# mLSTM decays of an encoder layer, formed tile by tile instead of blocks apart first

## What was changed

The two functions `decays_apart` and `decays_within` become one, `decays(h, tiles)`. For each tile and direction it forms the blocks apart and then the diagonal block. It is called for tiles 0 and 1 at o = 1 and for tiles 2 and 3 at o = 2. Before its first exponential it waits for both directions' masked rows, where `decays_apart` waited for each direction's before that direction's blocks.

```diff
-                def decays_apart(h):
+                def decays(h, tiles):
 
                     w = n * MH + h
-                    if h >= 2:
-                        act.wait_ge(num_psum, w - 1)
-                    elif h == 1:
-                        act.wait_ge(gla_done, n + 1)
-                    for d in range(2):
-                        act.wait_ge(mr_ready, 2 * w + d + 1)
-                        for i in range(SB):
+                    if 0 in tiles:
+                        if h >= 2:
+                            act.wait_ge(num_psum, w - 1)
+                        elif h == 1:
+                            act.wait_ge(gla_done, n + 1)
+                        act.wait_ge(mr_ready, 2 * w + 2)
+                    for i in tiles:
+                        for d in range(2):
                             lo, hi = ((i + 1) * P, SEQ) if d == 0 else (0, i * P)
                             if hi > lo:
                                 act.activation(Dts[h % 2][:, i, dt_cols(d, i, lo, hi)], ps[:, 4 + d, lo:hi], ACT.Exp,
                                                bias=bias(h, d, i))
-
-                def decays_within(h):
-                    for i in range(SB):
-                        for d in range(2):
                             own = slice(i * P, (i + 1) * P)
                             act.activation(Dts[h % 2][:, i, dt_cols(d, i, i * P, (i + 1) * P)], mR[:, d, own], ACT.Exp,
                                            bias=bias(h, d, i)).then_inc(dt_ready, 1)
...
-                            decays_apart(h)
+                            decays(h, (0, 1))
                             if h == 0:
                                 act.activation(EM[:], EM[:], ACT.Exp, scale=-1.0).then_inc(em_ready, 1)
                         elif o == 2:
-                            decays_within(h)
+                            decays(h, (2, 3))
```

## What the kernel has to compute

```
fcum = jnp.cumsum(fc, axis=-1)
log_d = jnp.where(mask, fcum[..., :, None] - fcum[..., None, :] + ic[..., None, :], -jnp.inf)
inter = fcum + m_st[..., None]
m_t = jnp.maximum(inter, jnp.max(log_d, axis=-1))
qk = jnp.einsum('bhtd,bhsd->bhts', qc, kc) * jnp.exp(log_d - m_t[..., None])
...
den = w_inter * jnp.einsum('bhd,bhtd->bht', n_st, qc) + jnp.sum(qk, axis=-1)
hc = num / jnp.maximum(jnp.abs(den), jnp.exp(-m_t))[..., None]
...
h_f = mlstm_direction(qh, kh, vh, gp[0], lf_f)
h_b = flip(mlstm_direction(flip(qh), flip(kh), flip(vh), flip(gp[1]), flip(lf_b)))
h = jax.nn.sigmoid(heads(o_pre)) * (h_f + h_b)
```

## Where the time went without the edit

| what | value |
|---|---|
| median of 3 runs | 2783.92 us |
| the profiled execution's own time | 2781.21 us |
| its span | 2779.4 us |
| mean granted clock of PE | 0.989 |
| PE busy | 2657.5 us, 96% |
| DVE busy | 1724.6 us, 62% |
| ACT busy | 1251.6 us, 45% |
| POOL busy | 951.3 us, 34% |
| mean HBM traffic over the span | 82 GB/s |

### Profiler output for the unedited kernel

How to read it: one execution, slowest core, us unless ns; L and a number is a source line. 1 busy time by engine, 2 the same in 40 slices (tenths; PEclk the granted TensorE clock), 3 DMA queues, 4 the chain that set the end, 5 groups by cost and what they waited for, 6 DMA issues and landing times.

```text
span 2779.4 us, 39462 instructions
## 1 busy us (share of the span) xinstructions
PE 2657.5 (96%) x16160; PEld 2195.1 (79%) x16160; DVE 1724.6 (62%) x2584; ACT 1251.6 (45%) x1905; POOL 951.3 (34%) x392
## 2 busy tenths in 40 slices
PE   6998889999999999999999999999999999999999
PEld 5777888767787889877878788987787878788887
DVE  4776756677876454367787545437787655744445
ACT  3353543564654333265564333336656533333332
POOL 2321223323223443422322344442232244444443
PEclk9999999999999999999999999999999999999999
DMA  4211133211213332211221323231121322232222
GB/s 164 76 47 39 52 111 103 76 54 62 75 61 106 99 114 100 99 61 46 76 66 56 114 99 129 85 103 50 62 69 59 99 91 91 88 127 96 99 92 83
DMA packets 71532, 234.89 MB, mean 85 GB/s; under 512 B 7720, under 2 KB 9896, under 8 KB 71224
## 3 DMA queue, kind: packets, MB, share of 16 engines
q1 hardware_dynamic: 63872, 216.83, 23.1%
q10 hardware_dynamic: 7480, 15.53, 1.8%
HBM read 220.80 MB, written 8.39 MB: 82 GB/s over the span
## 4 chain that ended last, share of the span: by engine, by line
PE 75%; DVE 14%; ACT 7%; issue 3%; DMA 1%; SPq 0%; ACTq 0%; DVEq 0%
PE ps L468 21%; PE ps L469 20%; PE ps L470 20%; PE ps L855 3%; PE ps L711 2%; PE ps L721 2%; PE ps L654 1%; DVE x L1740 1%; DVE accv L1653 1%; DVE accv L1650 1%; PE ps L766 1%; DVE prob L1790 1%; PE ps L742 1%; ACT L1102 1%; ACT prob L1204 1%
## 5 line engine op out<-in xcount | busy, mean ns | idle before, releaser
L462 POOL TENSOR_TENSOR wlo<-raw,whi 128x1024 fp32r<-128x1024 f32 x388 | 951.1, 2461 | 1806.5 <-ACT whi L977 1806.5
L468 PE MATMUL ps<-hh,wlo 128*128 128x512 f32 x1968 | 791.7, 402 | 7.4 <-issue 5.7
L469 PE MATMUL ps<-hl,whi 128*128 128x512 f32 x1968 | 771.3, 392 | 0.0
L470 PE MATMUL ps<-hh,whi 128*128 128x512 f32 x1968 | 770.9, 392 | 0.0
L977 ACT ACTIVATE whi<-raw 128x1024 fp32r<-128x1024 f32 x388 | 399.5, 1051 | 117.7 <-PE ps L470 85.2
L468 PEld LDWEIGHTS ps<-hh,wlo 128*128 128x128 f32 x1968 | 371.5, 189 | 96.4 <-issue 20.9
L470 PEld LDWEIGHTS ps<-hh,whi 128*128 128x128 f32 x1968 | 371.7, 189 | 80.1
L469 PEld LDWEIGHTS ps<-hl,whi 128*128 128x128 f32 x1968 | 372.0, 189 | 76.6 <-issue 3.6
L1740 DVE TENSOR_TENSOR x<-x,ps 128x512 f32<-128x512 f32 x352 | 238.6, 685 | 232.9 <-PE ps L470 232.1
L468 PE MATMUL ps<-acth,wlo 128*128 128x512 f32 x688 | 278.7, 405 | 19.7 <-DVE x L1740 17.2
L469 PE MATMUL ps<-actl,whi 128*128 128x512 f32 x688 | 270.0, 392 | 0.0
(11 more groups left out here) (226 smaller groups left out, 3330.8 us busy)
## 6 DMA issues: line engine op xcount, KB each, us to landing
raw<-d_w_ffn SPq DMA_DIRECT2D x264, 512.0 KB, 3.2
raw<-d_w_units SPq DMA_DIRECT2D x124, 512.0 KB, 3.3
d_x_out<-x SPq DMA_DIRECT2D x32, 256.0 KB, 4.1
x<-d_x_in ACTq DMA_DIRECT2D x2, 2048.0 KB, 11.4
x<-d_x_out ACTq DMA_DIRECT2D x2, 2048.0 KB, 14.1
x<-d_x_in SPq DMA_DIRECT2D x8, 256.0 KB, 5.7
x<-d_x_in SPq DMA_DIRECT2D x4, 512.0 KB, 4.7
mR<-d_sel ACTq DMA_DIRECT2D x4, 400.0 KB
```

Source lines behind the costliest of these rows:

```text
L462: pool.tensor_tensor(wlo[:, u % SPLIT, :, :], raw[:, u % RAW, :].rearrange("p (k c) -> p k c", k=KT), whi[:, u % SPLIT, :, :].bitcast(F32) ...
L468: pe.matmul(out, stat[1], mov[0], start=first, stop=False)
L469: pe.matmul(out, stat[0], mov[1], start=False, stop=False)
L470: return pe.matmul(out, stat[0], mov[0], start=False, stop=last)
```

## On the chip

The changed kernel takes 2784.74 us (median of 15 executions, 2782.35 to 2792.33), the kernel before, measured beside it, 2780.20 us (median of 15, 2778.69 to 2784.78). That is 4.5 us more, within the 0.2% that the prediction takes as no change (the interval reaches past it), and a small loss all the same, since the interval leaves out 1. The forecast was 2.5 us more.

A forecast was written before the change was run, and what follows sets the result against it. PE is busy nearly all the time, so only its standstills count: 1.2 us at head 0 of runs 1 to 3 plus 0.65 + 0.65 us in run 0, +2.5 us on 2783.92, gives 2786.4 us; range 2779 to 2792 us.

The forecast's parts named there:

- no change: Whole kernel: a difference within 0.2%, 5.6 us, about what a measurement can tell; chance 0.73.
- The first place's length: ACT's first group of decay exponentials: seven blocks take 2.25 us against 2.16 us for six, ending 0.09 us later.
- The rival that switches cost: ACT: alternating PSUM and SBUF blocks lose overlap, up to 1.0 us a place, 6 us more, 2792.4 us; chance 0.08.
- The wait at head 0 of runs 1 to 3: ACT waits for the second masked row, starting 0.36 us later; PE pays 0.4 us a run, 1.2 us in all.
- Heads 1 to 3 at nothing: Runs 1 to 3: ACT starts 0.6 us later but then idles, so no cost; uncovered, 5.4 us for nine heads.
- my 21 us: Sign of being right: ACT's idle time for masked rows goes from 14.1 to about 21 us.
- Run 0: Head 0: no table load hides the wait; gg's Silu, DVE's product and PE's L845 come 0.65 us later.
- Head 2: Run 0: POOL's weight splits end 1.3 us later, costing PE another 0.65 us; its wait goes from 1.85 to 2.5 us.
- The sum: Whole kernel: 1.2 + 0.65 + 0.65 = +2.5 us, without slow-clock losses; chance 0.55.
- the clock: PE: longer waits bring more half-clock stretches, 1.7 us per 3.4 us; two give +5.9 us, 2789.8 us; chance 0.17.
- The forecast time: Whole kernel: median of three runs 2783.92 + 2.5 = 2786.4 us, 0.09% more.
- The earlier tile pays: PE's L845: waits for the weighting, up to 14.1 us, and slow stretches behind them go, 2765 us or so; chance 0.06.

The follow-up runs named there:

- e1: Changed kernel, but its first exponential waits for direction 0's masked row alone, the second row awaited before direction 1's block of tile 0: 2783.77 us, ratio 1.0003 to before.
- e12: Changed kernel plus three exponentials of 256 columns, into buffers nobody reads then, before head 0's first block in each run: 2789.20 us, ratio 1.0033 to before.
- e5: Changed kernel with the early start (first masked row alone) in run 0 only; runs 1 to 3 wait for both rows: 2782.86 us, ratio 1.0004 to before.
- e6: Kernel before, old decay order, with key-query products, weighting, numerators and normalising one place earlier: 2767.19 us, ratio 0.9947 to before.
- e9: e4 with the low part of head 0's queries (ql) formed two places earlier: 2769.81 us, ratio 0.9958 to before.
- e4: e1 with key-query products, weighting, numerators and normalising one place earlier: 2766.88 us, ratio 0.9947 to before.
- e8: e4 with only tile 0 at o = 1, and tiles 1 to 3 with EM behind them at o = 2: 2767.08 us, ratio 0.9950 to before.
- e2: Kernel before, old order, but both masked rows are waited for before the first block apart: 2783.55 us, ratio 1.0008 to before.

## Afterwards

### Why the prediction was right

- **The first place's length.** Forecast 2.25 us, measured 2.26 us; alone, in e1, it costs PE 0.02 to 0.09 us a run. The rival that switches cost is refuted: blocks from PSUM and SBUF by turns kept their rhythm, 0.25 us for the one from PSUM (765.02 to 765.27) and 0.29 us for the one from SBUF behind it.
- **The wait at head 0 of runs 1 to 3.** Forecast: ACT starts 0.36 us later, L1097 0.45 us, PE's wait about 4.6 us. Measured 0.32, 0.41 and 4.55 to 4.56 us. e1 takes the wait away and e12 scales the path: both move PE's wait by as much as ACT's. One reading was loose: the product does not end with POOL's split but 0.55 us behind it (760.16 against 759.61 before, 770.47 against 769.92 after). It moves along all the same.
- **Heads 1 to 3 at nothing.** ACT's idle time for masked rows went from 14.1 us in 10 to more than my 21 us, by the changed kernel's view of L1312:

```profile
  DVE mR L1968: 23.3, 15
```

  Five places that before did not stand for the row do now, and PE does not pay: e5, which has the late start in runs 1 to 3 and 20.4 us of such waits in 15, lies at 1.0004. The traces show it better. From head 1's row terms (L831) to head 3's last key-query product (L845) in run 1 PE took 59.37 us before, by its timeline:

```profile
768.49 0.40 PE L831 MATMUL ps<-Rs,selr 100*128 100x512 f32 x1
...
827.86 0.40 PE L845 MATMUL ps<-ql,ks 128*128 128x512 f32 x1
```

  and it takes 59.35 us in the changed kernel:

```profile
779.14 0.39 PE L831 MATMUL ps<-Rs,selr 100*128 100x512 f32 x1
...
838.49 0.40 PE L845 MATMUL ps<-ql,ks 128*128 128x512 f32 x1
```

- **Run 0.** Forecast 0.65 us at head 0, with a wait of 2.2 us. The wait is 2.46 us, but its end moved by less: from ACT's first exponential to DVE's product behind gg it is 335.29 - 327.78 = 7.51 us, and 333.92 - 326.41 = 7.51 us before, so the chain moved by ACT's 0.6 us alone (2.58 against 1.98 us of idle time), and the other 0.3 us are PE arriving sooner: from its first to its third product of head 0 it takes 332.98 - 329.11 = 3.87 us, before 332.54 - 328.33 = 4.21 us. That much the earlier tile gave, and the next wait took it back. e1 and e5 show the same 0.3 us, 1.85 and 1.84 against 1.53 us, without the late start. Head 2: forecast 2.5 us, measured 2.50 us.
- **The sum.** Forecast +2.5 us, measured +4.5 us by the medians. Among executions of the same mean granted clock the difference is near the sum's: at 0.988, 2785.27 us (mean of 6) against 2782.48 us (12 of the kernel before, from its runs beside the experiments, since those beside the change have no clock on record), at 0.989, 2783.88 (3) against 2781.20 us (7), so +2.8 and +2.7 us. The other three clocks that both kernels have, with four executions of the changed kernel, give +2.1, +5.5 and +2.7 us. So the term mis-sized is most likely the clock, which I kept out of the sum as a rival at 0.17; what brought the missing 2 us is not shown. It is not the two executions of 2792 us, since without them the changed kernel's median is still 2784.62 us. In the one of them that was profiled, the stretch behind run 0's longer wait brought the 6.3 us above. That this stretch is brought by the wait's length is not shown either: e5 had the short wait and no such stretch, but e12, with 3.54 us there, had one of 3.41 us only. The 3.4 us that the rival gives as lost in run 3 are also too many: PE was busy in 5.23 us of the stretch of 6.80 us, so it lost about 2.6 us there, an estimate.
- **What was luck.** The forecast time, 2786.4 us, lies only 1.7 us above the measured 2784.74 us because two errors went against each other: the median of three that it started from is 3.7 us above the median of 15, and the sum was 2.0 us short.
- **The earlier tile pays.** Refuted twice: in the changed kernel no wait of PE for the weighting got shorter, and in e6 the steps move up without it, for the same gain as with it.

### What to carry to other kernels

Work that is ready sooner earns nothing where its consumer stands in a queue behind something else; ask first what ended last, here L1097, the convolution and a product, and move the consumer ahead of that. When two waits for two parts are merged into one for both, price it at the engine's next urgent work, not at the work that waits. And when a wait is removed, look for the second one behind it: e9 took away 1.9 us and got 3.8 us in another name.

### What was not expected

- PE's half-clock stretches behind a wait of 2.5 to 2.7 us at run 0's head 0 were 13.65 us in the changed kernel's profile, 3.41 us in e4's and e6's and 6.83 us in e8's; behind 3.54 us in e12, 3.41 us. Behind 1.53 us (before), 1.85 us (e1) and 1.84 us (e5) none followed there. At run 0's head 2, 3.41 us followed behind 2.44 us in e2, and none behind 2.50 us in the changed kernel. How long the clock stays low is no function of the wait alone.
- The step of a place for the four heads' products, meant only as a test, is worth 13 to 15 us whatever the order of the decays. PE's pauses of over 0.3 us sum to 113.3 us before and 96.9 us in e4. The waits at L845 fall from 17.7 to 9.5 us and those at L892 for co from 9.3 to 2.5 us; those at L468 for x only fall from 17.2 to 16.2 us, as smaller ones have come for those that went.
- Not only the operation that I had named (L1992, now L1989) is held up while POOL splits weights: L1988 beside it, on the same eight columns, took 1.74 us, while a copy from PSUM just before took 0.17 us in the same stretch. L1988 ended at 368.21, when the first of POOL's pair did (368.19), as L1989 ended with the second.
